# One-layer streaming encoder on 8 cores: attention moved from half of TensorE's rows and columns to the full array, with the softmax division after the values, and scores negated for one VectorE pass

### Which function is being tuned?

```python
xn = rmsnorm(x, g_mix)
cb, cc, ch, q, k, v, ga, gb = split(xn @ w_in)          # 3x512, 3x512, 2x1024 columns
ya = (cb * causal_conv(cc * ch)) @ w_conv_out

def band_attend(q, k, v, q_pos, k_pos, rel_bias):
    s = einsum('bqhd,bkhd->bhqk', q, k) * (HEAD_DIM ** -0.5)
    bias = rel_bias[:, clip(q_pos[:, None] - k_pos[None, :], -128, 128) + 128]
    allowed = (k_pos >= 0) & (kc <= qc) & (kc >= qc - 8)     # kc, qc: chunk numbers
    s = where(allowed, s + bias, NEG_INF)
    return einsum('bhqk,bkhd->bqhd', softmax(s), v)

x = x + (sigmoid(ga) * ya + sigmoid(gb) * (o @ w_attn_out)) @ w_out
x = x + (silu(xn2 @ w1) * (xn2 @ w3)) @ w2                # xn2 = rmsnorm(x, g_ffn), hidden 2816
y = rmsnorm(x, g_final)
```

### Which lines change?

Scores: the queries are written negated into `qz`, once for each head, with the other head's 64 rows zero, so that every score matmul uses 128 rows, and the masked corner is computed with the rest instead of being left out. The bias tile is negated too, gets 64 zero columns ahead of each head's 256, a block of 320 columns for the far keys with the mask in it, and VectorE adds and takes the minimum in one `tensor_tensor_reduce` of 640 columns; ScalarE's exponential has scale -1. Values: the transposed probabilities become the stationary operand (128x128) and the values the moving one (64 columns), and the output has queries on partitions. The step N is gone for prompt tiles: VectorE scales the outputs of the 8 heads by the reciprocal sums once per 128 queries, and a new step O turns those by four transposes, which ScalarE copies to `oT`. ScalarE writes the queries in 8 instructions of 64 partitions in place of 4 of 128. The sample tile keeps N and its values.

```diff
@@ -24,7 +24,8 @@
-MASKV = -30000.0
+MASKV = 30000.0
+HUGE = 3.0e38
...
@@ -125,16 +126,20 @@
         return at
     last = len(segs) - 1
     if t < 0:
-        for k in range(35):
+        for k in range(36):
             p = min(last, (k * 27) // 32)
-            at[p] += [(name, k - d) for d, name in enumerate("SNTV") if 0 <= k - d < 32]
+            at[p] += [(name, k - d) for d, name in ((0, "S"), (2, "T"), (3, "V")) if 0 <= k - d < 32]
+            if k >= 4 and (k - 4) % 8 == 7:
+                at[p].append(("O", (k - 4) // 8))
         return at
     if t + 1 < SAMPLE:
         for k in range(32):
             p = (k * 23) // 8
-            for d, name in ((4, "V"), (3, "T"), (1, "N"), (0, "S")):
+            for d, name in ((4, "V"), (3, "T"), (0, "S")):
                 at[p + d].append((name, k))
-        order = {"V": 0, "T": 1, "N": 2, "S": 3}
+            if k % 8 == 7:
+                at[p + 5].append(("O", k // 8))
+        order = {"O": 0, "V": 1, "T": 2, "S": 3}
     else:
         for s, p in enumerate((0, 8, 24, 40)):
             at[p].append(("C", s))
@@ -150,13 +155,12 @@
 
 def score_pieces(g, s):
 
-    cuts = [0, 64, 512 - 128 * s, 512, 640] if g.ti else [512 - 128 * s, 512, 640]
-    cuts = sorted(set(cuts))
+    cuts = sorted({0, 512 - 128 * s, 512, 640} if g.ti else {512 - 128 * s, 512, 640})
     out = []
     for a, b in zip(cuts[:-1], cuts[1:]):
         rel = a - (512 - 128 * s)
         ring = g.half * 512 + rel if rel >= 0 else (1 - g.half) * 512 + 512 + rel
-        out.append((a, b - a, ring, 64 if b <= 64 else 128))
+        out.append((a, b - a, ring))
     return out
...
-        qT = sbt("qT", [128, 4, 512], BF16)
+        qz = sbt("qz", [128, 4, 2, 512], BF16)
...
+        on = [sbt(f"on{i}", [128, 512], BF16) for i in range(2)]
-        bias = sbt("bias", [128, NH, 256], F32)
+        bias = sbt("bias", [128, NH + 1, 320], F32)
...
@@ -386,24 +394,25 @@
                 open_bank(("S", k % 2 if g.t == 0 else 0), (s_ex, UB[g.t] + k + 1))
                 if g.prompt:
                     s, h = k // 8, k % 8
-                    hp, hc = 64 * (h % 2), h // 2
-                    for (col, w, ring, m) in score_pieces(g, s):
-                        ins = e.matmul(ps.ap(col, [[1, w]], pn=m),
-                                       lhsT=qT.ap(hc * 512 + s * 128, [[1, m]], p0=hp, pn=64),
-                                       rhs=kT.ap(hc * 1024 + ring, [[1, w]], p0=hp, pn=64), start=True, stop=True)
+                    hc = h // 2
+                    for (col, w, ring) in score_pieces(g, s):
+                        ins = e.matmul(ps.ap(col, [[1, w]]), lhsT=qz.ap(h * 512 + s * 128, [[1, 128]]),
+                                       rhs=kT.ap(hc * 1024 + ring, [[1, w]]), start=True, stop=True)
                 else:
                     s, p = k // 4, k % 4
-                    for hp in (0, 64):
-                        q = qT.ap(p * 512 + s * 64, [[1, 64]], p0=hp, pn=64)
-                        e.matmul(ps.ap(0, [[1, 512]], p0=hp, pn=64), lhsT=q,
-                                 rhs=kT.ap(p * 1024 + (s % 2) * 512, [[1, 512]], p0=hp, pn=64), start=True, stop=True)
-                        ins = e.matmul(ps.ap(512, [[1, 64]], p0=hp, pn=64), lhsT=q,
-                                       rhs=kS.ap(p * 256 + s * 64, [[1, 64]], p0=hp, pn=64), start=True, stop=True)
+                    q = qz.ap(p * 1024 + s * 128, [[1, 128]])
+                    e.matmul(ps.ap(0, [[1, 512]]), lhsT=q, rhs=kT.ap(p * 1024 + (s % 2) * 512, [[1, 512]]),
+                             start=True, stop=True)
+                    ins = e.matmul(ps.ap(512, [[1, 64]]), lhsT=q, rhs=kS.ap(p * 256 + s * 64, [[1, 64]]),
+                                   start=True, stop=True)
                 close(ins, "S", g.t, k)
 
             def turn_probabilities(g, k):
                 open_bank("T", (s_pt, UB[g.t] + k + 1))
-                e.wait_ge(s_p, UB[g.t] + k + 1)
+                if g.prompt:
+                    e.wait_ge(s_ex, UB[g.t] + k + 1)
+                else:
+                    e.wait_ge(s_p, k + 1)
                 p = pr[k % 2]
                 if g.prompt:
                     for j in range(0 if g.ti else 4 - k // 8, 5):
@@ -420,16 +429,15 @@
             def values(g, k):
                 if g.prompt:
                     s, h = k // 8, k % 8
-                    hp, hc = 64 * (h % 2), h // 2
                     if h == 0:
-                        open_bank("O", (s_oT, 4 * g.t + s + 1))
+                        open_bank("O", (s_on, 4 * g.t + s + 1))
                     e.wait_ge(s_pt, UB[g.t] + k + 1)
                     js = list(range(0 if g.ti else 4 - s, 5))
                     for j in js:
                         b = s - 4 + j
                         vb = g.half * 4 + b if b >= 0 else (1 - g.half) * 4 + 4 + b
-                        ins = e.matmul(psO.ap(hc * 128, [[1, 128]], p0=hp, pn=64),
-                                       lhsT=va.ap(vb * 512 + h * 64, [[1, 64]]), rhs=pT[k % 2].ap(j * 128, [[1, 128]]),
+                        ins = e.matmul(psO.ap(h * 64, [[1, 64]]), lhsT=pT[k % 2].ap(j * 128, [[1, 128]]),
+                                       rhs=va.ap(vb * 512 + h * 64, [[1, 64]]),
                                        start=(j == js[0]), stop=(j == 4), skip_group_check=True)
                 else:
                     s, p = k // 4, k % 4
@@ -447,6 +455,14 @@
                                    skip_group_check=True)
                 close(ins, "V", g.t, k)
 
+            def turn_outputs(g, s):
+                open_bank("T", (s_oT, 4 * g.t + s + 1))
+                e.wait_ge(s_on, 4 * g.t + s + 1)
+                for hc in range(4):
+                    ins = e.transpose(out=psT.ap(hc * 128, [[1, 128]]), in_=on[s % 2].ap(hc * 128, [[1, 128]]),
+                                      identity=ident.ap(0, [[1, 128]]))
+                close(ins, "O", g.t, s)
+
             def cached_keys(s):
                 e.wait_ge(d_kc, 16 * (s + 1))
                 for kb in range(4):
...
@@ -625,13 +645,18 @@
                 g = geos[t + 1] if t + 1 < NT else None
                 for (what, k) in STEPS[t][pos]:
                     if what == "S":
-                        e.wait_ge(s_mx, UB[g.t] + k + 1)
+                        e.wait_ge(s_mx, UB[g.t] + k + 1 if g.prompt else UB[g.t] + 2 * k + 2)
                         if k >= 2:
                             e.wait_ge(s_pe, PEN["T", g.t, k - 2])
                         c0 = 0 if g.ti or not g.prompt else 512 - 128 * (k // 8)
                         w = (640 if g.prompt else 576) - c0
+                        if g.prompt and k % 8 == 0 and 4 * g.t + k // 8 >= 2:
+                            e.wait_ge(s_ri, 4 * g.t + k // 8 - 1)
+                        if not g.prompt and k == 0:
+                            e.wait_ge(s_ri, 64)
+                        col = k % 16 if g.prompt else k % 2
                         e.activation(out=pr[k % 2].ap(c0, [[1, w]]), in_=slot(g.t, k).ap(c0, [[1, w]]), func=AF.Exp,
-                                     bias=nmx.ap(k % 2, [[1, 1]]), accum_out=rs.ap(k % 2, [[1, 1]])).then_inc(s_ex)
+                                     scale=-1.0, bias=nmx.ap(k % 2, [[1, 1]]), accum_out=rs.ap(col, [[1, 1]])).then_inc(s_ex)
                     elif what == "T":
                         e.wait_ge(s_pe, PEN["T", g.t, k])
                         if k >= 2:
@@ -645,11 +670,10 @@
                             e.activation(out=pT[k % 2].ap(0, [[1, 512]]), in_=psT.ap(0, [[1, 512]]), func=AF.Copy)
                             e.activation(out=pT[k % 2].ap(512, [[1, 128]], p0=hp, pn=64),
                                          in_=psT.ap(512, [[1, 128]], p0=hp, pn=64), func=AF.Copy).then_inc(s_pt)
-                    elif what == "V" and g.prompt and k % 8 == 7:
-                        s = k // 8
-                        e.wait_ge(s_pe, PEN["V", g.t, k])
-                        e.activation(out=oT.ap(s * 128, [[512, 4], [1, 128]]), in_=psO.ap(0, [[128, 4], [1, 128]]),
-                                     func=AF.Copy).then_inc(s_oT)
+                    elif what == "O":
+                        e.wait_ge(s_pe, PEN["O", g.t, k])
+                        e.activation(out=oT.ap(k * 128, [[512, 4], [1, 128]]),
+                                     in_=psT.ap(0, [[128, 4], [1, 128]]), func=AF.Copy).then_inc(s_oT)
                     elif what == "V" and not g.prompt and k % 4 == 3:
                         s = k // 4
                         e.wait_ge(s_pe, PEN["V", g.t, k])
@@ -672,8 +696,14 @@
                 if nx:
                     for m in range(4):
                         src = bank("q", t + 1, m)
-                        e.activation(out=qT.ap(m * 512, [[1, nx.n]]), in_=src.ap(0, [[1, nx.n]]), func=AF.Copy,
-                                     scale=0.125).then_inc(s_q)
+                        for i in range(2):
+                            if nx.prompt:
```

(110 more changed lines are left out.)

### What does the profiler show before the change?

How to read it: one execution, slowest core, us unless ns; L and a number is a source line. 1 busy time by engine, 2 the same in 40 slices (tenths; PEclk the granted TensorE clock), 3 DMA queues, 4 the chain that set the end, 5 groups by cost and what they waited for, 6 DMA issues and landing times.

```text
span 4528.4 us, 73429 instructions; the slowest of 8 cores (4511.9 to 4528.4 us)
## 1 busy us (share of the span) xinstructions
PE 4249.4 (94%) x23630; PEld 2037.3 (45%) x24088; DVE 2258.3 (50%) x4199; ACT 1582.0 (35%) x3019; POOL 384.6 (8%) x610
## 2 busy tenths in 40 slices
PE   5899999997999999999999999999999999999897
PEld 2344444443444444444444444444444444444445
DVE  3554544553455554455455455455555555454443
ACT  2334233341333334333233433333333433434221
POOL 1100101010010100101010010101010010100100
PEclk9999999998999999999999999999999999999998
DMA  8687756654353534435353433535353343434546
GB/s 165 133 156 200 170 148 202 163 191 153 129 184 115 188 119 150 156 128 175 124 188 126 171 129 133 179 115 182 135 181 124 131 172 122 173 129 162 163 129 232
DMA packets 121412, 704.77 MB, mean 156 GB/s; under 512 B 13416, under 2 KB 17512, under 8 KB 60904
## 3 DMA queue, kind: packets, MB, share of 16 engines
q1 hardware_dynamic: 107632, 625.33, 39.8%
q0 software_dynamic: 13296, 67.38, 9.2%
q10 hardware_dynamic: 120, 7.34, 0.4%
HBM read 691.31 MB, written 83.39 MB: 171 GB/s over the span
## 4 chain that ended last, share of the span: by engine, by line
PE 87%; issue 4%; DVE 3%; DMA 3%; ACT 3%; another core or an unknown queue 0%; POOL 0%; DVEq 0%; SPq 0%; ACTq 0%; POOLq 0%
PE psd L365 52%; PE psd L372 22%; PE psS L391 4%; PE psO L431 4%; PE psT L410 3%; DMA wring<-wsc 1%; PE psd L380 1%; ACT pr L633 1%; DMA xbuf<-xp 1%; DMA wsc<-wring 1%; ACT junk L600 1%; ACT pT L641 0%; DVE nmx L770 0%; ACT sa L695 0%; DVE xT L744 0%
## 5 line engine op out<-in xcount | busy, mean ns | idle before, releaser
L365 PE MATMUL psd<-xT,wring 128*128 128x512 bf16 (+1 forms) x10589 | 2408.2, 376 | 73.6 <-DVE va L838 22.4
L365 PEld LDWEIGHTS psd<-xT,wring 128*128 128x128 bf16 x10880 | 1002.5, 98 | 1187.4 <-issue 131.7
L372 PE MATMUL psd<-wring,arena 128*128 128x512 bf16 x2814 | 662.0, 380 | 19.0 <-DVE arena L857 7.7
L633 ACT ACTIVATE pr<-psS,nmx 128x640 bf16<-128x640 f32 (+5 forms) x512 | 375.5, 733 | 842.9 <-DVE nmx L770 748.8
L853 DVE SCALAR_TENSOR_TENSOR sa<-sa,psd 128x512 f32<-128x512 f32 (+1 forms) x374 | 251.0, 671 | 559.9 <-ACT sa L695 435.1
L641 ACT ACTIVATE pT<-psT 128x640 bf16<-128x640 bf16 (+4 forms) x512 | 324.9, 635 | 538.6 <-PE psT L410 534.6
L767 DVE TENSOR_TENSOR psS<-psS,bias 128x256 f32<-128x256 f32 (+1 forms) x496 | 209.1, 422 | 434.2 <-PE psS L391 430.4
L695 ACT ACTIVATE sa<-psd 128x512 f32<-128x512 f32 (+1 forms) x374 | 217.6, 582 | 584.3 <-PE psd L365 523.2
L372 PE MATMUL psd<-wring,xT 128*128 128x512 bf16 x1683 | 389.6, 386 | 22.6 <-DMA wring<-wsc 18.4
L372 PEld LDWEIGHTS psd<-wring,arena 128*128 128x128 bf16 x2904 | 261.1, 98 | 317.7 <-issue 31.3
L770 DVE TENSOR_REDUCE nmx<-psS 128x1 f32<-128x640 f32 (+4 forms) x496 | 371.4, 749 | 52.9 <-DVE psS L767 2.3
(11 more groups left out here) (79 smaller groups left out, 2688.1 us busy)
## 6 DMA issues: line engine op xcount, KB each, us to landing
wring<-wsc SPq DMA_DIRECT2D x390, 1024.0 KB, 5.6
wring<-wsc SPq DMA_DIRECT2D x91, 768.0 KB, 4.7
wring<-wt POOLq DMA_DIRECT2D x52, 1024.0 KB, 10.4
xbuf<-xp SPq DMA_DIRECT2D x64, 512.0 KB, 8.1
yp<-xbuf SPq DMA_DIRECT2D x64, 512.0 KB, 6.7
xst<-xp SPq DMA_DIRECT2D x60, 512.0 KB, 8.5
wsc<-wring SPq DMA_DIRECT2D x26, 1024.0 KB, 10.6
wring<-wt POOLq DMA_DIRECT2D x11, 768.0 KB, 9.9
```

Of the source, the lines that this page charges most:

```text
L365: ins = e.matmul(psf[b].ap(0, [[1, g.n]]), lhsT=wu(k0 + kc, c0, 128), rhs=rhs.ap(kc * 512, [[1, g.n]]), start=(kc == 0), stop=(kc == nk - 1))
L372: ins = e.matmul(psf[b].ap(0, [[1, 512]]), lhsT=lhs.ap((k0 + kc) * 512 + sub * 128, [[1, 128]]), rhs=wu(kc, 0, 512), start=(first and kc = ...
L633: e.activation(out=pr[k % 2].ap(c0, [[1, w]]), in_=slot(g.t, k).ap(c0, [[1, w]]), func=AF.Exp, bias=nmx.ap(k % 2, [[1, 1]]), accum_out=rs. ...
```

### How fast was the old version?

| | before |
|---|---|
| time, median of 3 runs | 4624.23 us (4522.96 to 4660.61) |
| profiled execution, slowest core | span 4528.4 us (all cores 4511.9 to 4528.4) |
| TensorE matmul busy | 4249.4 us (94%) |
| TensorE weight loads (beside the matmuls) | 2037.3 us (45%) |
| VectorE busy | 2258.3 us (50%) |
| ScalarE busy | 1582.0 us (35%) |
| granted TensorE clock, mean of a core | 0.987 to 0.990 |
| TensorE's share of the chain that ended last | 87% |

### What happened to the run time?

New time over old: 0.9433, so faster.

The kernel after takes 4267.59 us (median of four runs; 4266.84 to 4269.66) against 4574.81 us (median of four; 4522.96 to 4660.61) before. Two of the four runs before took 2 to 3% longer than the other two; single executions of most kernels here do so, with a lower granted clock on one die or both, and the comparisons leave them out. The ratio is then 0.9433, with a 95% interval of 0.9415 to 0.9452. In microseconds that is 4525 to 4267, 258 us less.

What follows compares the result with a forecast made beforehand. TensorE was taken as the bound, its matmuls filling 94% of the span. 4528 - 261 (values and scores, 512 units) + 14 (new transposing steps) = 4281 us; predicted 4285 us, 8 times in 10 between 4225 and 4385 us.

Steps and rivals of the forecast that it cites:

- Going in and out: TensorE around half-array attention steps: going into one costs about 0.1 us, going out probably as much.
- The values' new step: TensorE's values step, full-array after the change: 0.28 us against 0.10 + 0.40, a gain of 0.22 us a unit.
- The scores' gain: TensorE's score step, full-array with one matmul fewer: about 0.30 us against 0.10 + 0.49, gaining 0.29 us a unit.
- The new hand-over: VectorE to TensorE and ScalarE once per 128 queries: a whole segment of slack, may cost a few us.
- VectorE off the path: VectorE, half idle, loses the scaling pass and gets one 640-column pass for two; it lies off the path.
- The lower clock: Rival, whole run: fuller array's clock falls from 0.99 to about 0.93, gain gone, near 4540 us; no separate chance given.

### Why was the prediction right, and where its terms missed?

The forecast was 4285 us, faster by over 2%, from two observations: a step on half of the array costs TensorE more than a full-array step with the same columns, and the dense matmuls ahead of it take 0.1 us longer. Measured were 4267.59 us. A "unit" below is the attention of 128 queries and one head; there are 512, and 128 of them, in the streams' first tiles, have fewer keys.

**The main cause: the array changes its shape.** The shape is the rows by columns of the array that a matmul uses. Before, TensorE went from 128x128 to 128x64 and back for the values, and from 128x128 to 64x128 and back for the scores, in each of 512 units; in 384 of them the scores had a first piece of 64x64 as well, next to the masked corner. With the scores alone put back on 64 rows, the new kernel took 88 us more, a third of the 258 us. With both heads' values loaded at once, so that the values alone used 128 columns, the old kernel took 91 us less. With the 64x64 piece alone merged into its neighbour, it took 34 us less. Together that is 213 us: about 80% of the gain is changes of shape. The cost can be seen at the start of the weight loads. In the new kernel the first load of a values step (L439) runs ahead of its first matmul by 0.22 us (1824.29 against 1824.51), hidden under the dense matmul before it; in the old one (L431) it starts with it (both at 2053.53), after an idle stretch of the loader:

```profile
1824.29 0.40 PEld L439 LDWEIGHTS psO<-va,pT 128*128 128x128 bf16 x5
```

```profile
2053.53 0.30 PEld L431 LDWEIGHTS psO<-pT,va 128*64 128x64 bf16 x5 [0.42 <-issue]
2053.93 2.06 PEld L365 LDWEIGHTS psd<-xT,wring 128*128 128x128 bf16 x11
```

The Trainium skill, TensorEngine Tiling (Array Packing), section Key Properties, says that changing the tiling mode, and not just the tile, drains the TensorE. This case's traces agree in that every change costs time: five transposes take 0.28 us ahead of a full-array step and 0.37 us ahead of a half-array one; by the starts of the single matmuls it is the last of the five that grows, from 56 to 149 ns, so 93 ns for a change. Whether the array is drained in that time, no view shows.

**Going in and out, 0.1 us each: right.** The guess that going out costs as much as going in was confirmed: with only the rows of the scores changed in the new kernel, the step ahead grew by 0.10 us and the score step itself by 0.10 us.

**The values' new step: mis-sized.** The prediction took 0.28 us for it, as for the transposes with their five weight loads. It measured 0.145 us. The loads between these full-array matmuls are hidden, and the pace is that of the moving columns, 28 ns for 64. Giving the moving operand 128 columns again in the new kernel brought the step to 0.28 us and the kernel 51 us up. So the swap of operands was worth 51 us that the sum did not have; for the values as a whole the runs give 91 + 51 = 142 us, 0.28 us a unit, against 0.22 us or 113 us forecast.

**The scores' gain: near in size, but not understood.** The forecast of 0.29 us a unit, 148 us in all, lumped the 64x64 piece into "half array". It is a change of its own, 0.12 us. And the sum multiplied by 512 units, while the 128 units of the first tiles have narrower scores and no such piece. By the starts in the traces a unit with that piece gained about 0.32 us and one without it 0.20 us. By the runs the scores gave 88 + 34 = 122 us, 0.24 us a unit.

**The new hand-over: called a few us, is 52 us of waits.** The prediction gave the step that turns the outputs a whole segment of slack, and set its cost against shorter waits of the attention. Those did shorten, from 39.3 to 9.5 us for the values and the scores, but the new step brought more. TensorE waits for VectorE's scaling in 31 of 64 such steps, 1.4 us on average and 43.7 us in all, and 8.4 us more for ScalarE's copy out of the same memory bank. The reason is the order of the two engines' programs: ScalarE had an exponential ahead of the tanh of the feed-forward, VectorE had the product with that tanh ahead of the scaling, and so it began at 1832.66 us, 2.1 us after TensorE had left the values at 1830.53. With that step placed two segments later the wait for VectorE went, but 40.3 us of waits for ScalarE's copy came, and the kernel gained 10 us.

**The total: in part luck.** The sum took 247 us of work off TensorE and nothing for waits. On the cores with complete records TensorE's busy time fell by about 295 us (4286 to 4293 before, 3988 to 3998 after), and its waits rose by about 40 us (212 to 220 before, 250 to 264 after), which makes about 255. So work that was forecast too small and waits that were left out nearly cancel, and the total came out closer than its terms.

**VectorE off the path: right in the main.** Leaving the bias addition and the scaling of the probabilities out of the old kernel, about 400 us of VectorE's time, brought about 26 us of 4525, by the fastest run of each. The single pass for bias and minimum is a good instruction, 828 ns and a read of 142 ns for what took 429 and 824, but it is not where most of the time came from.

**The lower clock: hardly.** The cores were granted 0.983 to 0.987 on average after and 0.987 to 0.990 before, so nearly all of both runs at the level of 2.4 GHz. The rival, a fall to 0.93, did not come. The difference of 0.003 to 0.004 would be 13 to 17 us of 4267 us (an estimate); what made it was not tried.

The effects that the runs measured one by one do not add up exactly. The four that gave time make 88 + 34 + 91 + 51 = 264 us, the relief of VectorE up to 26 us, the new step's own matmuls take 15 us and its waits 52 us: 223 us against 258 measured. Part of the rest may be that a single change is partly waited away: both heads' values at once took 109 us of work off the old kernel by the trace and 91 us off its time, the merged piece 46 and 34 us. The rest was not separated.

### What carries over to other kernels?

When TensorE is the bound and small steps are woven between dense ones, read steps from start to start and look where the first weight load begins: if it begins with its matmul and not ahead of it, although TensorE did not wait there, suspect a change of the array's shape. (Behind a wait it begins with its matmul in these traces too.) In these kernels zero-filled rows, a masked corner that is computed after all, or a doubled stationary operand cost nothing, and using half of the array between full-array matmuls did. When a step moves to another engine's output, place it by what the in-order engines have ahead of it, not by the distance in matmuls; a wait that is moved may only change its name.

### What did the runs show of the hardware?

- A change of the array's shape cost TensorE about 0.1 us. From the start of the last matmul ahead of the change to the next start, 56 ns grew to 149 ns for a 128-column matmul, 216 to 309 ns for a 512-column one, and 28 to 146 ns for a 64-column one between 64x64 and 64x128.
- Five matmuls with new 128x128 stationary operands and 64 moving columns took 0.145 us, 28 ns each, although one load lasts 98 ns in the trace.
- The VectorE pass that adds two tensors in PSUM and SBUF and keeps the minimum took 828 ns for 128x640, the plain reduction 824 ns; reading the accumulator of the pass took another 142 ns.
- The Trainium skill, TensorE: Matmul & The Clock Gate, section Back-to-back issue gap, gives about 81 ns a matmul as the sustained pace of load and matmul pairs at 128 moving columns. This trace has 56 ns for them between full-array neighbours (five in 0.28 us). The measurement decides.
